# A decoder trunk kernel: the first projection's tile pairs by seven block products instead of eight, later weight tiles split where they are used

## The chip, the cores and the metric

The kernel runs on one core of a Trainium2 chip. The metric is the device time of one execution in microseconds (us). TensorE (PE) multiplies, VectorE (DVE) and ScalarE (ACT) work elementwise and can read PSUM, GpSimd (POOL) works elementwise on SBUF, and SyncE (SP) issues nearly all DMAs, in the order in which its program names them. Each engine runs its own program strictly in order, and waits on semaphores.

## The reference, cut to what matters

```python
h = layer_norm(x, ln0_g, ln0_b)                       # x: 2048 tokens x 1024
proj = einsum('btd,dc->btc', h, w_in[0])              # 1024 x 4096 weights
qa, ka, va, qb, kb, vb, gate = split(proj)            # 6 parts of 512 columns, gate 1024
ya = dilated_mixture(qa, ka, va, rel_bias)            # windows (128,1), (512,4), (2048,16)
yb = stick_breaking(qb, kb, vb)                       # causal, products of 1 - sigmoid
y  = concatenate([ya, yb]) * silu(gate)
h  = layer_norm(alpha * h + y @ w_out[0] + b_out[0])
```

All is float32. The kernel gets float32 accuracy out of TensorE's float32r by splitting each operand into a high and a low part and adding three products: high by high, high by low, low by high.

## The kernel before, in words

The projection's output is kept transposed: 32 weight tiles of 128 columns ("tiles"), each [1024, 128], by 4 chunks of 512 tokens. One group is one tile by one chunk: 8 steps over k, 3 matmuls of 128x512 each, 24 in all, into one PSUM bank. Tiles 0 to 19 are projected in `front_phase`, tiles 20 to 31 in `stick_phase` between the matmuls of the stick-breaking mixer.

`front_phase` (its nested functions named as in the code):

- x arrives in 16 tiles of 128 tokens. VectorE takes their moments (`moments`, L546 and L550), GpSimd the reciprocal root, and the tiles are normalised (`norm_first` on ScalarE, L502, for the first chunk, `normalise` on VectorE, L554, for the others). TensorE transposes them (`transposes`, L378), ScalarE applies gain and bias in PSUM (`normed`, L461) and writes the high part (L464), VectorE the low part (`low_h`, L565).
- The steps run over 4 chunks of 8 k. In each step TensorE does the products of the LEAD = 3 first tiles for this k, as the high and low parts come (`products`, L385), and then the transposes of two steps ahead. After these 12 groups come tiles 3 to 19, each over the 4 chunks: 68 groups with no waiting for x.
- A weight tile is loaded (`load_w`), its high part is written by ScalarE (`high_w`, L456) and its low part by VectorE (`low_w`, L559).
- Each finished bank is read twice: `first` on ScalarE writes the high part (or the sigmoid of the gate), `second` on VectorE the low part (or the product), into one of two `st` buffers, which SyncE stores (`store`). For the mixers' values ("vb", "va") the bank is first copied or turned into differences of neighbouring tokens (`shifted` and `out_of_acc`), transposed on TensorE (L407), and then written.
- Tiles 20 to 31 are also split here (`A_AT`: L539 on ScalarE, L642 on VectorE) and written to DRAM as high and low parts (`wa_d`).

`stick_phase`: 320 steps over heads, query and key blocks. A step has two score matmuls, a sigmoid in PSUM on ScalarE (L1097), a scan on VectorE (L1152), transposes (L1043), a high part (L1105) and a low part (L1160), and two value matmuls. `deal` writes out by fixed costs how many of the 1152 projection matmuls (48 groups of 24, `project`, L1074) follow each step. `load_wa` fetches high and low part of the tile, 512 KB each, when the group that held the slot is done. GpSimd adds the block ends and multiplies by the gate once per 512 queries (L1011, L1014), and otherwise waits. `dilated_phase` and the output projection follow, unchanged.

## Time and profile before

| | us |
|---|---|
| device time, three runs | 1632.99 median, 1631.93 to 1633.24 |
| the profiled execution | 1635.06, its span 1633.3, so 1.76 around it |
| front phase, first projection matmul to the stick phase's first | 18.59 to 493.5 |
| stick phase's last projection matmul | 1129.3 |
| busy: PE, DVE, ACT, POOL | 1598.9 (98%), 1112.2 (68%), 727.5 (45%), 382.1 (23%) |

The span runs from the first to the last instruction of one execution. A matmul's busy time overlaps that of the next; what a matmul costs is the distance from start to start. An engine's idle time before a group stands with what ended it. The chain of work that ended last is followed back from the last instruction: 88% of it is PE.

### The profile page before, as it was taken

To read this page: it belongs to the slowest core of one execution; us is meant where nothing else is said; L and a number is where in the kernel's file an instruction comes from. 1 tells how busy PE (TensorE), PEld (TensorE's weight loads), DVE (VectorE), ACT (ScalarE), POOL (GpSimd) and SP (SyncE) were. 2 spreads that over 40 slices of the span, in tenths; PEclk is the share of its full clock that TensorE was granted. 3 is DMA by queue.
4 is the path that set the end of the run, shared out by engine and by line. 5 is a ranking of instruction groups with operands and counts; after the bars stand their busy time and mean duration, and the time that the engine had idled before them with its cause. 6 is when DMAs were issued, how large, how long until landed. Compare 5 with 4: busy or idle time off the path is not lost.

```text
span 1633.3 us, 26457 instructions
## 1 busy us (share of the span) xinstructions
PE 1598.9 (98%) x9102; PEld 1376.3 (84%) x9102; DVE 1112.2 (68%) x2188; ACT 727.5 (45%) x1788; POOL 382.1 (23%) x236
## 2 busy tenths in 40 slices
PE   5999999999999999999999999999999999999997
PEld 4777888888888888888888888887999999987886
DVE  5731124322227888888888888888678787878888
ACT  5541113201224555555555555555677667641000
POOL 2200000000000111111111111012577778761232
PEclk9999999999999999999999999999999999999999
DMA  5434666645659564945485548532667777465542
GB/s 182 154 120 117 219 232 229 209 145 170 217 198 283 181 197 147 285 161 181 164 270 168 181 153 236 165 127 77 192 157 205 191 203 197 137 204 187 166 153 78
DMA packets 183052, 295.55 MB, mean 181 GB/s; under 512 B 51801, under 2 KB 108500, under 8 KB 178132
## 3 DMA queue, kind: packets, MB, share of 16 engines
q1 hardware_dynamic: 180756, 294.01, 58.1%
q8 instruction: 62, 1.02, 0.3%
q14 instruction: 58, 0.48, 0.1%
q10 hardware_dynamic: 2080, 0.01, 0.1%
q0 software_dynamic: 96, 0.04, 0.0%
HBM read 185.66 MB, written 104.01 MB: 177 GB/s over the span
## 4 chain that ended last, share of the span: by engine, by line
PE 88%; DVE 4%; DMA 3%; SPq 1%; POOL 1%; issue 1%; ACT 1%; DVEq 0%; ACTq 0%; POOLq 0%
PE proj L385 25%; PE proj_a L1074 16%; PE out_ps L1898 7%; PE wt_ps L1043 7%; PE oa_ps L1461 6%; PE z_ps L1033 4%; PE o_ps L1059 4%; PE z_ps L1032 4%; PE o_ps L1057 4%; PE pt_ps L1442 3%; PE s_ps L1433 3%; PE s_ps L1434 2%; SPq L1351 1%; DMA b_col<-in_ln_b 1%; PE vtp L407 1%
## 5 line engine op out<-in xcount | busy, mean ns | idle before, releaser
L1097 ACT ACTIVATE z_ps<-z_ps 128x512 f32<-128x512 f32 (+2 forms) x320 | 165.8, 518 | 277.1 <-PE z_ps L1033 276.9
L1152 DVE TENSOR_TENSOR_SCAN W<-z_ps,W,zeros 128x512 f32<-128x512 f32 x192 | 245.8, 1280 | 55.4 <-ACT z_ps L1097 55.0
L385 PE MATMUL proj<-h_hi,w_hi 128*128 128x512 f32 x608 | 243.9, 401 | 4.9 <-DVE h_lo L565 3.7
L385 PE MATMUL proj<-h_hi,w_lo 128*128 128x512 f32 x608 | 238.0, 391 | 0.0
L385 PE MATMUL proj<-h_lo,w_hi 128*128 128x512 f32 x608 | 237.4, 390 | 0.0
L1495 ACT ACTIVATE prob<-neg_s,rows 128x256 f32<-128x256 f32 (+1 forms) x384 | 173.6, 453 | 89.7 <-DVE rows L1542 89.0
L1160 DVE TENSOR_TENSOR WT_lo<-wt_ps,WT_hi 128x512 fp32r<-128x512 f32 (+1 forms) x320 | 187.7, 587 | 5.9 <-ACT WT_hi L1105 5.9
L1105 ACT ACTIVATE WT_hi<-wt_ps 128x512 fp32r<-128x512 f32 (+1 forms) x320 | 169.9, 531 | 10.8 <-PE wt_ps L1043 9.3
L1043 PE MATMUL wt_ps<-ident,W 128*128 128x128 f32 x1088 | 171.9, 273 | 0.1
L1542 DVE CUSTOM_DVE_ANT_0 neg_s<-s_ps,h_lo 128x256 f32<-128x256 f32 (+1 forms) x384 | 122.9, 363 | 63.9 <-PE s_ps L1434 54.5
L1011 POOL TENSOR_TENSOR y_sum<-y_sum,ends 64x512 f32<-64x512 f32 x32 | 33.1, 1033 | 565.0 <-DVE y_sum L1167 565.0
L1043 PEld LDWEIGHTS wt_ps<-ident,W 128*128 128x128 f32 x1088 | 133.0, 140 | 30.9 <-DVE WT_lo L1160 2.9
L1074 PE MATMUL proj_a<-h_lo,wa_hi 128*128 128x512 f32 x384 | 152.5, 397 | 0.0
L1461 PE MATMUL oa_ps<-va,PT 128*128 128x64 f32 x1200 | 151.7, 268 | 0.0
L1074 PE MATMUL proj_a<-h_hi,wa_hi 128*128 128x512 f32 x384 | 151.6, 395 | 0.0
L1074 PE MATMUL proj_a<-h_hi,wa_lo 128*128 128x512 f32 x384 | 151.3, 394 | 0.0
L1461 PEld LDWEIGHTS oa_ps<-va,PT 128*128 128x128 f32 x1200 | 146.8, 192 | 0.0
L1057 PE MATMUL o_ps<-WT_hi,dv 128*128 128x512 f32 (+1 forms) x320 | 141.4, 442 | 0.0
L385 PEld LDWEIGHTS proj<-h_hi,w_hi 128*128 128x128 f32 x608 | 114.7, 189 | 29.6 <-DVE h_lo L565 6.1
L385 PEld LDWEIGHTS proj<-h_hi,w_lo 128*128 128x128 f32 x608 | 114.5, 188 | 24.8
L385 PEld LDWEIGHTS proj<-h_lo,w_hi 128*128 128x128 f32 x608 | 114.9, 189 | 21.8
L1152 DVE TENSOR_TENSOR_SCAN W<-z_ps,ones_above 128x128 f32<-128x128 f32 (+3 forms) x128 | 104.4, 816 | 29.3 <-ACT z_ps L1097 27.7
(196 smaller groups left out, 3136.1 us busy)
## 6 DMA issues: line engine op xcount, KB each, us to landing
wa_hi<-wa_d SPq DMA_DIRECT2D x48, 512.0 KB, 3.7
wa_lo<-wa_d SPq DMA_DIRECT2D x48, 512.0 KB, 4.8
wa_d<-x_sb SPq DMA_DIRECT2D x24, 512.0 KB, 3.7
va_d<-st SPq DMA_DIRECT2D x48, 256.0 KB, 2.7
va<-va_d SPq DMA_DIRECT2D x12, 1024.0 KB, 8.5
w_raw<-in_w_tiles SPq DMA_DIRECT2D x18, 512.0 KB, 5.0
x_sb<-in_x SPq DMA_DIRECT2D x16, 512.0 KB, 5.5
qk_hi_d<-st SPq DMA_DIRECT2D x32, 256.0 KB, 2.6
```

The source lines that it names most:

```text
L385: last = pe.matmul(acc_of(n)[:], w[w_slot(t)][:, k, :], h[ch][:, k, :], start=(k, a) == (0, 0), stop=(k, a) == (KD - 1, 2))
L1043: last = pe.transpose(t_ps[n % T_SLOTS][:, i * P:(i + 1) * P], W[(QB * u + i) % W_SLOTS][:, j * P:(j + 1) * P], ident[:])
L1057: pe.matmul(o[:, cols], dv[h % 2][:, c * QB + j, :], WT_hi[n % PART_SLOTS][:, cols], start=c == g and j == 0, stop=False)
L1074: last = pe.matmul(acc[a % 2][:], wt[a % 2][:, k, :], ht[ch % 2][:, k, :], start=rest == 0, stop=rest == KD * 3 - 1)
L1097: act.activation(z_ps[n % Z_SLOTS][:, 0:width], z_ps[n % Z_SLOTS][:, 0:width], ACT.Sigmoid, scale=-SCALE).then_inc(w_done, 1)
L1105: act.activation(WT_hi[n % PART_SLOTS][:, cols], t_ps[n % T_SLOTS][:, cols], ACT.Copy) \
L1152: dve.tensor_tensor_scan(W[n % W_SLOTS][:, 0:width][:, ::-1], z_ps[n % Z_SLOTS][:, 0:width][:, ::-1], above[:, ::-1], first, ALU.mult, ALU ...
L1160: dve.tensor_tensor(WT_lo[n % PART_SLOTS][:, cols], t_ps[n % T_SLOTS][:, cols], WT_hi[n % PART_SLOTS][:, cols].bitcast(F32), ALU.subtract) ...
L1461: last = pe.matmul(out, PT[b % PART_SLOTS][:, w], v[c][:, idx - nk + 1 + kb, par * DH:(par + 1) * DH], start=(kb == 0), stop=(kb == nk - 1))
L1495: last = act.activation(prob[b % SCORE_SLOTS][:, col:col + nk * P], neg_s[b % NEG_SLOTS][:, col:col + nk * P], ACT.Exp, scale=-1.0, bias=r ...
L1542: last = dve.tensor_tensor_reduce(out=neg_s[b % NEG_SLOTS][:, col:col + nk * P], in0=s_ps[b % 2][:, col:col + nk * P], in1=bias[par][:, c, ...
L1898: last = pe.matmul(acc[(n % FIRST) * HALVES + half][:], y_of(y, n, k), wo(w, i)[:, cols], start=(i, a) == (0, 0), stop=(i, a) == (KD - 1, 2))
```

## The change

The first projection of tiles 4 to 19 is done in pairs: two tiles (a, b) by two chunks by two halves of k is a product of 2x2 blocks, A by B, where a block of A is one tile's half of k and a block of B one chunk's half of k. Seven block products of 4 k-steps (12 matmuls) take the place of eight. Their operands are blocks and sums of blocks: four sums of weights (S1 to S4, `weigh`) per pair and pass, four of activations (T1 to T4, `t1` to `t4`) per pass, all on VectorE, each split into high and low part. The seven results are added up on VectorE (`combine`, seven sums per pair) into four results in SBUF, after ScalarE has copied the first to SBUF (`copy_p1`). There are two passes, over chunks 0 and 1 and over chunks 2 and 3; each loads all 20 weight tiles. The first four tiles of each pass are done directly, step by step. Pairs of weight blocks live in a ring of nine half-tiles.

The differences of tokens for "vb" are now made on VectorE from the results in SBUF (`differences`), after the block products. At the passes' border the last pair's sums, x tiles of the next chunk and its normalisation run beside the last pair's products; the first two transposes of the new pass stand inside the seventh product.

The tiles 20 to 31 are no longer split in the front phase nor written to `wa_d`. In the stick phase one raw tile of 512 KB is loaded per group into two buffers, and GpSimd writes high and low part (`split_wa`). The chunks are taken there in the order 2, 3, 0, 1. The last result's high and low parts are written in the stick phase's step 1.

```diff
-    LEAD = 3
+HALF = KD // 2
+PASSES = 2
+LEAD = 4
+PAIRS = (W_TILES - LEAD) // 2
+PRODUCTS = 7
+RING = 9
+    A11, A12, S4, S2, S1, S3, A22 = range(PRODUCTS)
+    OPERAND = ((0, 0), (0, HALF), (1, HALF), (2, HALF), (2, 0), (3, 0), (3, HALF))
+    BANK = (0, 1, 2, 3, 0, 1, 3)
+    SPLIT_ORDER = (A11, A12, S4, S2, S1, A22, S3)
...
+            for p in range(PASSES):
...
+                        if r == (4 if i == 0 else 2) and i + 1 < PAIRS:
+                            sp.wait_ge(s_done, 4 * (PAIRS * p + i + 1))
+                            sp.wait_ge(w_split, block_split(p, i, A22))
+                            load_raw(i + 1)
...
+                            if i == PAIRS - 1 and r == 2:
+                                sp.wait_ge(w_split, block_split(0, PAIRS - 1, S3))
+                                for n in range(QB):
+                                    load_x(2 * QB + n)
...
+            def product(p, i, r):
+                pe.wait_ge(w_split, block_split(p, i, r))
+                product_bank(p, i, r)
...
+                for j in range(HALF):
+                    if i == 0 and r in T_OF:
+                        pe.wait_ge(t_lo_done, 4 * HALF * p + HALF * T_OF[r] + j + 1)
+                    if p + 1 < PASSES and i == PAIRS - 1 and r == PRODUCTS - 1 and j >= HALF - T_SLOTS:
+                        transposes(p + 1, j - (HALF - T_SLOTS))
+                    pe.matmul(bank[:], w_hi[:, ws + j, :], h_hi[h][:, first_k + j, :],
+                              start=j == 0, stop=False)
+                    pe.matmul(bank[:], w_hi[:, ws + j, :], h_lo[h][:, first_k + j, :], start=False, stop=False)
+                    last = pe.matmul(bank[:], w_lo[:, ws + j, :], h_hi[h][:, first_k + j, :], start=False, stop=j == HALF - 1)
+                last.then_inc(used, 1)
...
+                for i in range(PAIRS):
+                    last_of_pass = p + 1 < PASSES and i == PAIRS - 1
+                    for r in range(PRODUCTS):
+                        if r == 0 and i > 0:
+                            combine(p, i - 1, SUM21)
+                        if r == 2:
+                            combine(p, i, SUM11)
+                        if r == 4:
+                            combine(p, i, U2)
+                        if r == 5:
+                            combine(p, i, U4)
...
+                        if r == 6:
+                            combine(p, i, U3)
+                            combine(p, i, SUM22)
+                            combine(p, i, SUM12)
...
+                                if i == 1:
+                                    for which in SUM_ORDER:
+                                        weigh(p, 1, which)
+                                low_block(p, i, S4)
+                                low_block(p, i, S2)
...
+                        if last_of_pass:
+                            if r in (3, 4):
+                                moments(QB * 2 * (p + 1) + 2 * (r - 3))
+                                moments(QB * 2 * (p + 1) + 2 * (r - 3) + 1)
+                            if r in (2, 3, 5, 6):
+                                low_lead(p + 1, (2, 3, 5, 6).index(r))
...
             def load_wa(a):
                 if a >= 2:
-                    sp.wait_ge(a_done, a - 1)
-                for part, tile in enumerate((wa_hi, wa_lo)):
-                    sp.dma_start(tile[a % 2][:].bitcast(F32), wa_d[a % A_TILES, part]).then_inc(wa_loaded[a % 2], 16)
+                    sp.wait_ge(wa_split, a - 1)
+                sp.dma_start(wa_raw[a % 2][:], w_tiles[W_TILES + a % A_TILES]).then_inc(wa_loaded[a % 2], 16)
...
+            def split_wa(a):
+                pool.wait_ge(wa_loaded[a % 2], 16 * (a // 2 + 1))
+                if a >= 2:
+                    pool.wait_ge(a_done, a - 1)
+                pool.tensor_copy(wa_hi[a % 2][:], wa_raw[a % 2][:]).then_inc(wa_hi_done, 1)
+                pool.wait_ge(wa_hi_done, a + 1)
+                pool.tensor_tensor(wa_lo[a % 2][:], wa_raw[a % 2][:], wa_hi[a % 2][:].bitcast(F32),
+                                   ALU.subtract).then_inc(wa_split, 1)
...
                     if rest == 0:
-                        pe.wait_ge(wa_loaded[a % 2], 32 * (a // 2 + 1))
+                        pe.wait_ge(wa_split, a + 1)
```

## Rows read from the trace of the kernel before

**Rows 1.** the page's costliest groups, line 385: busy us, mean ns, idle

```profile
L385 PE MATMUL proj<-h_hi,w_hi 128*128 128x512 f32 x608 | 243.9, 401 | 4.9 <-DVE h_lo L565 3.7
```

**Rows 2.** two stretches: length, busy PE, PEld, DVE, ACT, POOL, clock, DMA share, GB/s

```profile
200.00:300.00 100.00, 100.00 (x469) 82.86 (x468) 30.88 (x55) 26.27 (x54) 0.00 (x0) 1.00 0.67 231
600.00:800.00 200.00, 200.00 (x1092) 168.06 (x1091) 173.08 (x224) 110.40 (x223) 23.16 (x20) 1.00 0.59 186
```

**Rows 3.** the chain that ended last, merged: start us, length us, what

```profile
405.97 5.47 PE proj L385 x24
411.44 0.44 PE vtp L407 x4
411.88 81.63 PE proj L385 x360
```

**Rows 4.** groups of instructions of the front phase: busy us, mean ns, idle before

```profile
L461 ACT ACTIVATE ln_tp<-ln_tp,b_col,g_col 128x512 f32<-128x512 f32 x32 | 24.0, 751 | 36.7 <-PE ln_tp L378 36.0 <-DMA b_col<-in_ln_b 0.7
L559 DVE TENSOR_TENSOR w_lo<-w_raw,w_hi 128x1024 fp32r<-128x1024 f32 x18 | 22.1, 1225 | 20.8 <-ACT w_hi L456 20.8
L565 DVE TENSOR_TENSOR h_lo<-ln_tp,h_hi 128x512 fp32r<-128x512 f32 x32 | 22.0, 688 | 31.2 <-ACT h_hi L464 31.2
L546 DVE BATCH_NORM_STATS2 stats<-x_sb 128x6 f32<-128x512 f32 x32 | 20.4, 678 | 5.5 <-DMA x_sb<-in_x 5.5
L464 ACT ACTIVATE h_hi<-ln_tp 128x512 fp32r<-128x512 f32 x32 | 19.1, 598 | 1.0
L456 ACT ACTIVATE w_hi<-w_raw 128x1024 fp32r<-128x1024 f32 x18 | 19.0, 1057 | 12.8 <-DMA w_raw<-in_w_tiles 10.9 <-PE proj L385 1.8
L554 DVE TENSOR_SCALAR x_sb<-x_sb,mv,rstd 128x1024 f32<-128x1024 f32 x12 | 9.3, 774 | 0.5 <-POOL rstd L356 0.5
L502 ACT ACTIVATE x_sb<-x_sb,shift,rstd 128x1024 f32<-128x1024 f32 x4 | 4.9, 1236 | 5.9 <-POOL shift L361 5.9
```

**Rows 5.** VectorE in order of time: start us, length us

```profile
43.66 0.68 DVE L585 TENSOR_TENSOR st<-proj,st 128x512 fp32r<-128x512 f32 x1
44.26 1.28 DVE L546 BATCH_NORM_STATS2 stats<-x_sb 128x6 f32<-128x512 f32 x2
45.57 0.21 DVE L550 BATCH_NORM_AGGREGATE mv<-stats 128x2 f32<-128x12 f32 x1
```

**Rows 6.** ScalarE and TensorE at the start, in order of time

```profile
16.43 0.75 ACT L461 ACTIVATE ln_tp<-ln_tp,b_col,g_col 128x512 f32<-128x512 f32 x1 [0.67 <-DMA b_col<-in_ln_b]
18.59 0.79 PE L385 MATMUL proj<-h_hi,w_hi 128*128 128x512 f32 x1 [1.70 <-DVE h_lo L565]
22.60 1.05 PE L378 MATMUL ln_tp<-ident,x_sb 128*128 128x128 f32 x4
```

**Rows 7.** DMA issues of two kinds: count, KB each, median us to landing

```profile
w_raw<-in_w_tiles SPq DMA_DIRECT2D x18, 512.0 KB, 5.0
x_sb<-in_x SPq DMA_DIRECT2D x16, 512.0 KB, 5.5
```

**Rows 8.** the same columns as rows 2, just after the stick phase

```profile
1144.00:1146.00 2.00, 1.85 (x9) 1.85 (x10) 1.62 (x9) 2.00 (x13) 0.00 (x0) 0.50 0.30 70
```

**Rows 9.** the stick phase's projection matmuls, last part: first and last start

```profile
L1074 PE MATMUL proj_a<-h_hi,wa_lo x384: 387/395/476, 493.8 to 1129.3; 128*128 128x512 f32 x192
```

**Rows 10.** GpSimd's groups in the whole run, those nearest to a tile split

```profile
L1624 POOL TENSOR_TENSOR y_pos<-y_pos,term 128x1024 f32<-128x1024 f32 x14 | 33.2, 2375 | 1.1
L1879 POOL TENSOR_TENSOR y_pos<-y_pos,term 128x1024 f32<-128x1024 f32 x2 | 6.7, 3326 | 0.2
L1721 POOL CAST h_hi<-rows 128x1024 fp32r<-128x1024 f32 x2 | 2.1, 1038 | 0.0
```

**Rows 11.** GpSimd and VectorE side by side late in the stick phase; VectorE's mean

```profile
1123.60 1.29 POOL L1014 TENSOR_TENSOR y_sum<-y_sum,gate 64x512 f32<-64x512 f32 x1
1124.37 1.28 DVE L1152 TENSOR_TENSOR_SCAN W<-z_ps,W,zeros 128x512 f32<-128x512 f32 x1 [0.26 <-ACT z_ps L1097]
L1152 DVE TENSOR_TENSOR_SCAN W<-z_ps,W,zeros 128x512 f32<-128x512 f32 x183 | 234.3, 1280 | 54.3 <-ACT z_ps L1097 54.0
```

More of the change, by code:

```diff
@@ L150, in front_phase, with result, early @@
             V_INDEX[n] = len(V_INDEX)
-    V_GROUPS = list(V_INDEX)
+    V_RESULTS = list(V_INDEX)
+    VB_TILES = KIND.count("vb")
+    VB_LAST = max(n for n, kind in enumerate(KIND) if kind == "vb")
     STORES = {"qk": 2, "gate": 1, "vb": 1, "va": 3}
-    VB_FIRST = next(n for n, kind in enumerate(KIND) if kind == "vb")
-    VB_LAST = max(n for n, kind in enumerate(KIND) if kind == "vb")
+    def result(p, i, c):
+        return PER_PASS * p + 2 * LEAD + 4 * i + c
+    def early(p, chunk, t):
+        return PER_PASS * p + LEAD * chunk + t
@@ new lines, in high_block @@
+            def high_block(p, i, r):
+                if r in (A11, A12, A22):
+                    act.wait_ge(raw_loaded, 32 * (PAIRS * p + i + 1))
+                    src = raw[r == A22][:, 0:HALF, :] if r == A11 else raw[r == A22][:, HALF:KD, :]
+                else:
+                    act.wait_ge(s_done, 4 * (PAIRS * p + i) + SUM_ORDER.index(r) + 1)
+                    src = sums[r].rearrange("p (k c) -> p k c", k=HALF)
+                if p > 0 or i > 0 or r != A11:
+                    act.wait_ge(used, emptied(p, 2 * LEAD + PRODUCTS * i + r))
+                act.activation(w_hi[:, w_block(p, 2 * LEAD + PRODUCTS * i + r), :], src, ACT.Copy).then_inc(w_hi_done, 1)
@@ new lines, in low_t, with combine @@
+            def low_t(p, j, which):
+                dve.wait_ge(t_hi_done, 4 * (HALF * p + j) + which + 1)
+                if which == T2_:
+                    dve.wait_ge(t24_done, 2 * (HALF * p + j) + 2)
+                tile, k = T_PLACE[which]
+                dve.tensor_tensor(h_lo[tile][:, k + j, :], full[tile - 2][:, k + j, :],
+                                  h_hi[tile][:, k + j, :].bitcast(F32), ALU.subtract).then_inc(t_lo_done, 1)
+            def combine(p, i, what):
+                f11, f21 = f_tile(p, i, C11), f_tile(p, i, C21)
+                f12, f22 = f_tile(p, i, C12), f_tile(p, i, C22)
+                r, before, old, a, new = {SUM11: (A12, None, (1, C11), p1, f11), U2: (S2, None, (2, C21), p1, f21),
+                                          U4: (S1, U2, (1, C12), f21, f12), U3: (S3, U4, None, f21, f21),
+                                          SUM22: (S3, U3, (1, C22), f12, f22), SUM12: (S4, SUM22, None, f12, f12),
+                                          SUM21: (A22, SUM12, None, f21, f21)}[what]
+                dve.wait_ge(used, made(p, i, r))
+                if before is None:
+                    dve.wait_ge(p1_copied, PAIRS * p + i + 1)
+                else:
+                    dve.wait_ge(sum_done, summed(p, i, before))
+                if old is not None and i >= old[0]:
+                    dve.wait_ge(second_done, result(p, i - old[0], old[1]) + 1)
+                dve.tensor_tensor(new, acc[BANK[r]][:], a, ALU.add).then_inc(sum_done, 1)
@@ L648, with __init__ @@
+            combine(PASSES - 1, PAIRS - 1, SUM21)
+            second(result(PASSES - 1, PAIRS - 1, C21))
+        return FrontEnd(m.semaphores, close, settle, last_first, last_second, (w_split, PASSES * (LEAD + PRODUCTS * PAIRS)), used,
+                        made, (sum_done, SUMS * PASSES * PAIRS), (vend_stored, 16),
+                        [(st_stored[slot], stored_by(len(RESULTS) - ST_SLOTS + slot)) for slot in range(ST_SLOTS)])
 class FrontEnd:
-    def __init__(self, spent, close, settle, second_done, groups, h_stored, wa_stored, wa_counts, w_split, w_tiles):
+    def __init__(self, spent, close, settle, last_first, last_second, weights_split, used, made, sums, vend_stored, stores):
@@ L1080, in _ @@
             pe.wait_ge(q_zeros_set, Q_SLOTS)
-            pe.wait_ge(front.second_done, front.groups)
+            pe.wait_ge(*front.sums)
             for s in range(STEPS + VALUES_LAG):
@@ L1184, in _ @@
                     scan(s)
+                if s == 1:
+                    front.last_second(dve)
+                if s == LOW_LAG:
+                    for landed, count in front.stores:
+                        dve.wait_ge(landed, count)
                 if 0 <= s - LOW_LAG < STEPS:
```

971 lines of the change are left out of this document (623 added, 348 removed).

## The prediction, written before the kernel was run

> **What bounds the kernel now.** I read the costliest groups of the page first, then the stretches by stage, then the chain. In the first projection's largest group of matmuls TensorE sat idle for 4.9 us in all [rows 1]; in the front phase VectorE is busy for 31 us of 100 and ScalarE for 26 while TensorE never stops, and in the stick phase VectorE is busy for 173 of 200, TensorE again for all of it [rows 2]. The chain shows what a matmul costs: 360 of them take 81.63 us, 0.2268 each, and four transposes take 0.44 [rows 3]. So the front phase is TensorE's count of matmuls by 0.2268, and the other engines have room. Whatever takes matmuls away there moves the end, until a wait of TensorE replaces them.
>
> **Products removed.** The 16 pair-passes (8 pairs, 2 passes) take 84 matmuls instead of 96: 192 fewer, by 0.2268 [rows 3]: -43.5 us. The direct groups and all transposes keep their counts.
>
> **Work added beside a pair.** One product is 12 x 0.2268 = 2.72 us, a pair 19.05. A 512-wide VectorE operation lasts 0.69 and the next starts 0.60 after it, or 0.03 after its end if it waits for it [rows 4, 5], so 0.72 in a dependent row. A pair has 7 sums, 4 weight sums, 7 low parts, 4 `second`: 22 x 0.60 and some six waits at 0.12, 13.9 us. A "vb" pair has four `differences` more, which I put at 0.9 (one wide operation, two narrow ones): 17.5 us against 19.05 + 4 x 0.44 = 20.8. ScalarE has 12 operations of 0.60 [rows 4], 7.2 us. Both fit, and the waits do too: the third bank's or slot's release always lies a product or more ahead. The nearest one is the raw tiles of the next pair. They are asked for once the low part of A22 is done, about 4.5 us into the pair, take 0.5 to 1 to issue and 5.0 to land [rows 7], are there at 10.5; four weight sums with two result sums and a `second` between, then the low part of the next A11, bring it to about 16; it is wanted at 19.05. Cover 3 us. I take 0 for the steady pairs; if the two tiles together land 4 us later, 14 pairs pay about 1.2 each, 17 us; a gain is excluded, since TensorE has no idle time there to give back.
>
> **Start of a pass, pairs 0 and 1.** Counted from the first product. Here the T low parts and the direct groups' `second` come on top: 33 VectorE operations in 19 us. Turn by turn, each result sum held until 0.3 after its product: turn 2 ends at 10.2, turn 3 at 12.6, turn 4 (U2, two T3 low parts, S3) at 15.0. The S3 product is wanted at 13.6: 1.4 us of waiting. Pair 1 then computes all four of its weight sums in its own turn 0, in a dependent row (2.9 us), behind six operations left from turn 6; ScalarE's high part of S4 0.6, VectorE's low part 0.7: S4 is ready at 27.8, wanted at 25.9: 1.9 us. Together 3.3 a pass, 6.6 us. Ends: 0, if VectorE gets its work a little earlier than I count it, and 12, if the step-by-step part before it (VectorE 22.9 us of the 24.6 that TensorE needs for 8 steps) also runs late.
>
> **Border of the passes.** In the last pair of pass 0 the four x tiles can be loaded only when the low part of S3 is done (4.9 us), since they lie over raw tiles and sums. First x tile 10.9 (0.5 issue, 5.5 landing [rows 7]). VectorE then has, in its order: two moments (1.44 each [rows 5]), the low part of a direct tile (1.13 from start to start, 1.225 long [rows 4]), U2, two moments: the last ends at 18.4. GpSimd's root (an estimate, 1.5), ScalarE's 1.24 [rows 4]: x is normalised at 21.1. TensorE wants it inside the seventh product, at 17.7, and everything behind in its program waits: 3.4 us. Then two sets of transposes and the rest of the product, to 23.5; VectorE is late with U4 and the chained U3, SUM22, SUM12 (22.8), ScalarE does `first` of that before the first step of the new pass (0.60, then 0.75 + 0.60), VectorE the low part: 25.8. Another 2.3. I take 5.7 us; ends 1 (x lands together and early) and 12.
>
> With TensorE stopped twice within 8 us its clock may fall. The trace has such a place: behind the stick phase, after some ten us of short matmuls with gaps, the granted clock stands at 0.50, 1.2 instead of 2.4 GHz [rows 8]; at the start nine matmuls took 4.01 us, 0.446 each [rows 6], half speed as well. Five us at half speed cost 2.4; ends 0 and 4. I take 2.4.
>
> The Trainium skill, "TensorE: Matmul & The Clock Gate" (HAM oscillation — how this bites in real kernels), describes a kernel in which TensorE waits for data between bursts of matmuls and begins every burst at the slow level. By it the border would pay after each of its two stops, and the upper end of 4 would be the value. The trace of before has no single stop of this length between matmuls, so it can't say.
>
> **Start of the kernel.** Four instead of three direct tiles, only the first split ahead. The first matmul is set by the vector that lands at 16.43 [rows 6], as before; the others' parts (1.06 on ScalarE, 1.225 on VectorE [rows 4]) come every 1.2 us, as three slow matmuls take 1.3. I take 0; ends -1 and 3.
>
> **Handover to the stick phase.** The first later tile is loaded once all blocks are split (7 us into the last pair) and SyncE has passed one store and four key loads: issued at 11.4, landed at 16.4. GpSimd's split: a cast of 1024 columns 1.04, a subtraction 2.38 [rows 10], 3.4 us: 19.8, wanted at 19.05. With semaphores 1.0 us. Low end 0; high end 3, by GpSimd's slowest such row, 3.33, and a cast twice as long.
>
> The Trainium skill, "SBUF — State Buffer" (two separate sides), says that a GpSimd operation reading SBUF and a VectorE operation with two SBUF inputs lock each other out for a whole instruction. VectorE's weight sums and weight low parts are such. By it the split would sit out a few of them, and the high end would be the right one. No row here shows the pair directly; 3.33 against 2.38 for one line's work in two stages [rows 10] is what it could look like.
>
> **Stick phase.** 48 groups in 635.5 us, 13.24 each [rows 9]; the plan's shortest is 6 steps where the mean is 6.7, 11.9 us. A split can start when the slot's group is over and must be done one group later: 3.4 (5.4 at most) in 11.9, with at most two operations like the one of 1.29 [rows 11] ahead. The raw tile is loaded a group earlier. GpSimd goes from 23 to about 74 us of 200, with nobody waiting. The DRAM traffic of the high and low parts falls by half; TensorE waits for none of it now. 0; ends 0 and the fourth rival below.
>
> **Sum.** -43.5 + 6.6 + 5.7 + 2.4 + 1.0 = -27.8 on a span of 1633.3: 1605.5. With 1.76 around it 1607.3 for such an execution; that one stood at 1635.06, 2.07 above the median of the runs, so the median becomes 1605.2. Forecast 1605, its own range 1598 to 1614.
>
> **Rivals.**
>
> 1. All waits hidden. The orders hold, x lands early: only 1 to 7 of the 15.7 us are left. 1590 to 1598. For it: VectorE is at 31 us of 100 [rows 2] and my margins at the pass start are 1 to 2 us. Against: the x tiles have no earlier place to land. 0.22.
>
> 2. VectorE's order sets the pace in the ordinary pairs as well, by late raw tiles or long sums: the 17 us above, or the high ends of two of the terms. 1614 to 1632. For it: 13.9 to 17.5 of 19 to 21 us of strictly ordered work with seven meeting points a pair, and SyncE's loads standing among waiting stores. 0.22.
>
> 3. No change, within 0.2% (1630 to 1636): nearly every product saved is given back. It needs 44 us of waits, over 2.5 in each pair, where the cover is 3. 0.03.
>
> 4. Slower: GpSimd's splits hold VectorE in the stick phase. Place: beside the scans. VectorE has 26.9 us of 200 free [rows 2]; the splits are 3.4 per 13.24 us, 51 of 200. If VectorE stood still for all of it, 24 us per 200 are missing, 77 over 636 us: 1682. It decides from 86 + 27.8 = 114 us of blocking, 2.4 per split. Against it: a scan that began while GpSimd's multiplication was running took 1.28, the mean of all [rows 11]. The lock just named would make this case, if a scan counted as having two SBUF inputs; by its words it has one, and the row agrees. Its neighbour, a split that is late for its group, needs 9 us where 5.4 is the worst row. 0.07.
>
> That the change doesn't do what it says (blocks of 4 k-steps cost more per matmul, more than 0.2268) has nothing for it in the trace: within a group and at its border the spacing is the same.
>
> **How the numbers follow.** Forecast 0.46, rivals 0.22, 0.22, 0.03, 0.07. A change of over 0.2% (3.3 us) is what a measurement can tell from none. Faster: 0.46 + 0.22 + 0.22 = 0.90; same 0.03; slower 0.07. The range 1592 to 1622 leaves out the lowest part of the first rival, the upper part of the second and the last two, about 0.2.
>
> **What would show it.** Right: 0.2268 a matmul inside the block products; 84 of them per pair in 19 to 21 us; TensorE's idle time in three places, before the products of S3 and S4 in pairs 0 and 1, inside the seventh product at the border with a granted clock of 0.5 behind it, and before the first projection matmul of the stick phase, whose length stays 635 to 640 us. Wrong: idle time before A11 or A12 in pairs 2 to 7 (rival 2), no stop over 2 us at the border (rival 1), scans longer than 1.28 or TensorE waiting for the later tiles' low parts (rival 4).

## The result, and the profile after

The changed kernel takes 1621.7 us (median of 12 executions, 1619.9 to 1637.4), the kernel before 1633.1 (12 executions, 1631.2 to 1638.7): ratio 0.9947, 95% interval 0.9925 to 0.9969 (the medians alone give 0.9930, inside it). Faster, but by 11.4 us of medians where 28 were forecast. The profiled execution has a span of 1619.1 us; it stood at 1633.3 before, so the spans differ by 14.2.

First the waits of TensorE in the front phase of the changed kernel, from the first projection matmul's wait on (waiting instruction, what it waited for, us in total, times, longest):

```profile
PE vtp L569 <- DVE x_odd L885: 7.0, 2, 5.2
PE proj L547 <- DVE w_lo L792: 6.5, 5, 2.1
PE ln_tp L494 <- ACT x_sb L676: 5.4, 1, 5.4
PE proj L547 <- DVE x_odd L868: 3.3, 3, 1.8
PE vtp L521 <- DVE h_lo L798: 2.4, 1, 2.4
PE ln_tp L494 <- DVE x_odd L776: 0.2, 1, 0.2
PE ln_tp L594 <- DMA lead_raw<-in_onehot: 0.2, 1, 0.2
```

Without the very first stop (2.4) that is 22.6 us, against 3.2 before: 4.9 less the first matmul's 1.7 [rows 1, 6]. One by one (start of the instruction, length, what, and in brackets the idle time ahead of it):

```profile
86.08 0.50 PE L547 MATMUL proj<-h_hi,w_hi 128*128 128x512 f32 x1 [1.10 <-DVE w_lo L792]
99.36 0.50 PE L547 MATMUL proj<-h_hi,w_hi 128*128 128x512 f32 x1 [2.10 <-DVE w_lo L792]
134.57 1.12 PE L569 MATMUL vtp<-ident,x_odd 128*128 128x128 f32 x4 [5.21 <-DVE x_odd L885]
229.77 0.47 PE L547 MATMUL proj<-h_hi,w_hi 128*128 128x512 f32 x1 [1.02 <-DVE x_odd L868]
246.16 0.47 PE L547 MATMUL proj<-h_hi,w_hi 128*128 128x512 f32 x1 [1.82 <-DVE x_odd L868]
253.22 1.11 PE L494 MATMUL ln_tp<-ident,x_sb 128*128 128x128 f32 x4 [5.44 <-ACT x_sb L676]
...
366.93 0.66 PE L569 MATMUL vtp<-ident,x_odd 128*128 128x128 f32 x4 [1.77 <-DVE x_odd L885]
...
499.53 0.30 PE L1459 MATMUL z_ps<-kb_both,qb_hi 128*128 128x128 f32 x1 [2.58 <-issue]
```

The first two are the products of S3 and S4 at the start of pass 0 (pass 1 has them at 323.55 and 336.54, 1.10 and 1.80 long), those at 246.16 and 253.22 are the border of the passes. Pairs are counted from 0 in each pass. The stop at 134.57, in pair 2 of pass 0, was in no term of the forecast, nor was the one at the same place of pass 1 (366.93), the one ahead of A12 in the last pair of pass 0 (229.77), or the one at 499.53, in the stick phase. What led to the first of these stands in the order of VectorE and of SyncE's queue:

```profile
119.33 0.46 SPq L384 DMA_DIRECT2D h_d<-h_hi  x1
119.83 0.46 SPq L384 DMA_DIRECT2D h_d<-h_lo  x1
122.28 1.65 SPq L379 DMA_DIRECT2D x_sb<-in_w_tiles  x2
...
132.36 0.69 DVE L835 TENSOR_TENSOR x_sb<-x_sb 128x512 f32<-128x512 f32 x1 [7.76 <-DMA x_sb<-in_w_tiles]
133.09 0.69 DVE L838 TENSOR_TENSOR x_sb<-x_sb 128x512 f32<-128x512 f32 x1
...
133.83 0.68 DVE L885 TENSOR_TENSOR x_odd<-x_odd 128x511 f32<-128x511 f32 x1
```

The next pair's raw tiles are asked for at 122.3, behind 2 MB of h stores issued 3 us earlier, and are there at 132.4, ten us later; the median landing of the tiles and of the h stores' low parts, from 112 to 140 us, is:

```profile
h_d<-h_lo SPq DMA_DIRECT2D x2, 1024.0 KB, 8.2
...
x_sb<-in_w_tiles SPq DMA_DIRECT2D x2, 512.0 KB, 8.7
```

VectorE stands for 7.76 us at the first weight sum (L835), and the differences (L885) that TensorE's transposes need are queued behind it, though their own input, a result sum, had been made before 124. In pass 1 the same pair has no h stores beside it and a stop all the same, a smaller one:

```profile
358.50 1.07 SPq L379 DMA_DIRECT2D x_sb<-in_w_tiles  x2
...
364.71 0.69 DVE L835 TENSOR_TENSOR x_sb<-x_sb 128x512 f32<-128x512 f32 x1 [3.89 <-DMA x_sb<-in_w_tiles]
```

TensorE's clock in pass 0 follows (length, busy PE, PEld, DVE, ACT, POOL, granted clock, DMA share, GB/s):

```profile
128.00:130.00 2.00, 1.36 (x6) 0.78 (x5) 0.00 (x0) 0.00 (x0) 0.00 (x0) 1.00 0.92 314
130.00:132.00 2.00, 0.00 (x0) 0.00 (x0) 0.00 (x0) 0.00 (x0) 0.00 (x0) 0.97 1.04 382
132.00:134.00 2.00, 0.00 (x0) 0.00 (x0) 1.60 (x5) 1.15 (x2) 0.00 (x0) 0.50 0.42 146
134.00:136.00 2.00, 1.43 (x6) 1.34 (x7) 1.97 (x4) 0.22 (x1) 0.00 (x0) 0.50 0.04 15
136.00:138.00 2.00, 2.00 (x6) 1.56 (x5) 2.00 (x4) 1.53 (x3) 0.00 (x0) 0.50 0.00 0
138.00:140.00 2.00, 2.00 (x9) 1.60 (x8) 0.90 (x3) 0.00 (x0) 0.00 (x0) 0.82 0.09 33
```

2.4 GHz until shortly before 132, 1.2 for nearly seven us, 2.4 again. "Lost clock" below is length times (1 - granted clock), here 3.4 us; of it 2.1 lie where TensorE had work. The border lost 3.4 as well, 2.5 of it on work, the stick phase's stop 1.7.

The stick phase's projection, first to last start, is 640.1 us for 635.5 [rows 9]; the splits and the scans beside them:

```profile
L1501 PE MATMUL proj_a<-h_hi,wa_lo x384: 387/395/628, 476.0 to 1116.1; 128*128 128x512 f32 x192
```

```profile
L1581 DVE TENSOR_TENSOR_SCAN W<-z_ps,W,zeros 128x512 f32<-128x512 f32 x192 | 245.8, 1280 | 55.4 <-ACT z_ps L1524 55.1
L1402 POOL CAST wa_hi<-wa_raw 128x1024 fp32r<-128x1024 f32 x48 | 49.9, 1039 | 499.7 <-PE proj_a L1501 296.5
L1404 POOL TENSOR_TENSOR wa_lo<-wa_raw,wa_hi 128x1024 fp32r<-128x1024 f32 x48 | 115.6, 2409 | 3.8
```

The scan's mean is 1280 ns as in [rows 11], a split 1.04 + 2.41 us.

### The profile page after: what moved, and what is told of

It is laid out like the page before. It is cut to its first block, busy times and chain, and to the rows that moved or that the text cites. A ratio compares the mean times of both kernels' runs of the same rounds, so it can differ in the third digit from the quotient of the medians.

```text
span 1619.1 us, 26946 instructions
## 1 busy us (share of the span) xinstructions
PE 1562.8 (97%) x8910; PEld 1341.8 (83%) x8910; DVE 1292.8 (80%) x2508; ACT 785.8 (49%) x1896; POOL 550.2 (34%) x340
## 4 chain that ended last, share of the span: by engine, by line
PE 65%; DVE 4%; DMA 3%; SPq 2%; issue 2%; POOL 1%; ACT 1%; DVEq 0%; POOLq 0%; ACTq 0%
PE proj_a L1501 16%; PE out_ps L2333 7%; PE wt_ps L1470 7%; PE oa_ps L1895 5%; PE z_ps L1460 4%; PE o_ps L1486 4%; PE z_ps L1459 4%; PE o_ps L1484 4%; PE pt_ps L1876 3%; PE s_ps L1867 2%; PE proj L550 2%; PE proj L547 2%; PE proj L549 2%; PE s_ps L1868 2%; SPq L1785 2%
## 5 line engine op out<-in xcount | busy, mean ns | idle before, releaser
L1581 DVE TENSOR_TENSOR_SCAN W<-z_ps,W,zeros 128x512 f32<-128x512 f32 x192 | 245.8, 1280 | 55.4 <-ACT z_ps L1524 55.1
L1402 POOL CAST wa_hi<-wa_raw 128x1024 fp32r<-128x1024 f32 x48 | 49.9, 1039 | 499.7 <-PE proj_a L1501 296.5
L547 PE MATMUL proj<-h_hi,w_hi 128*128 128x512 f32 x448 | 180.2, 402 | 9.8 <-DVE w_lo L792 6.5
L550 PE MATMUL proj<-h_hi,w_lo 128*128 128x512 f32 x448 | 175.9, 393 | 0.0
L549 PE MATMUL proj<-h_lo,w_hi 128*128 128x512 f32 x448 | 175.7, 392 | 0.0
L1459 PE MATMUL z_ps<-kb_both,qb_hi 128*128 128x512 f32 (+2 forms) x320 | 115.3, 360 | 2.8 <-issue 2.6
L1460 PE MATMUL z_ps<-kb_both,qb_lo 128*128 128x512 f32 (+2 forms) x320 | 117.1, 366 | 0.0
L1404 POOL TENSOR_TENSOR wa_lo<-wa_raw,wa_hi 128x1024 fp32r<-128x1024 f32 x48 | 115.6, 2409 | 3.8
```

The costliest lines, as they stand in the source:

```text
L547: pe.matmul(bank[:], w_hi[:, ws + j, :], h_hi[h][:, first_k + j, :], start=j == 0, stop=False)
L549: pe.matmul(bank[:], w_hi[:, ws + j, :], h_lo[h][:, first_k + j, :], start=False, stop=False)
L550: last = pe.matmul(bank[:], w_lo[:, ws + j, :], h_hi[h][:, first_k + j, :], start=False, stop=j == HALF - 1)
L1459: pe.matmul(z, q_hi2[group % Q_SLOTS][:, q], k_both[h % 2][:, k], start=True, stop=False)
L1460: pe.matmul(z, q_lo0[group % Q_SLOTS][:, q], k_both[h % 2][:, k], start=False, stop=True) \
L1581: dve.tensor_tensor_scan(W[n % W_SLOTS][:, 0:width][:, ::-1], z_ps[n % Z_SLOTS][:, 0:width][:, ::-1], above[:, ::-1], first, ALU.mult, ALU ...
```

## The experiments

Sixteen runs; ratios are to the kernel before on the same chip, with 95% intervals. Chips differ between groups, so variants are best compared within one.

**Does a product cost what the count says?** The product of S3 is computed twice, so a pair has 96 matmuls again.

```
                if r == S3:
                    ...the 12 matmuls of this product once more, start= as before, stop=False
```

> Every pair does its S3 product twice (12 more matmuls into the same bank, 192 in all, the count of the kernel before; the result is the same). It shows what the seventh-for-eighth exchange is worth inside the new order. Theory A (TensorE sets the pace, and the seven short stops of the changed kernel come from fixed latencies of VectorE and DMA): the front phase grows by 192 x 0.2275 = 43.7 us less what of the stops disappears behind the longer pairs, 5 to 10 us; the time stands 34 to 39 us above the changed kernel, about 1657. Rival (VectorE's amount of work sets the pace in all pairs): the added matmuls fill idle time, and it is less than 20 us longer, below 1641.

1654.8 us, ratio 1.0134 (1.0103 to 1.0166). The added 192 matmuls at 0.2268 are 43.5 us, the span grew by 33.4. The front phase grew by 28.8: 14.7 us went from it again, 12.3 of them stops (22.6 fell to 10.3). The stop ahead of S4 was gone, that at 134.57 was 2.55, the border's 4.4. The other 4.6 lie behind it, where this profile lost 10.2 us of clock and the changed kernel's 1.7. By the medians the run stands 33.1 above the changed kernel, a little under my 34 to 39. So the products removed were worth their full term, and the waits are what the shorter pair uncovered. The spacing says the same: in the last pair of pass 1 six products of 12 matmuls run from 456.32 to 472.64, 0.2267 us a matmul.

**The 5.21 us stop.** Two edits, either side of it: the stores moved away from the raw tiles, and the differences moved out from behind the weight sums.

```
-                            if i in (2, 3, 4) and r == 1:
+                            if i in (2, 3, 4) and r == 3:
```

> The stores of h in pairs 2, 3 and 4 are issued in turn 3, behind the next pair's raw tiles, instead of in turn 1, ahead of them. Theory A: the 5.2 us stop of TensorE before the first transposes of a vb pair in pass 0 comes from raw tiles that land late behind 2 MB of stores; it falls to 2 us or less and the half clock behind it goes: 5 to 7 us off the time. Rival (the raw tiles are asked for too late in any case): the stop stays at 4 us or more and the time is the same within 1 us.

```
+                            if PAIR_KIND[i] == "vb" and r == 3:
+                                differences(result(p, i, C11))
                             if i + 1 < PAIRS and r == 3:
                                 weigh(p, i + 1, S3)
```

(and the same call taken away behind `weigh`)

> VectorE makes the token differences of a vb pair's first result before the weight sums of the next pair, which wait for raw tiles. Theory A (the order behind a DMA wait is what stops TensorE): the 1.77 us stop in pass 1 goes; in pass 0 the transposes no longer wait, but the A22 product then waits for U2, which still stands behind the weight sums: 5.2 becomes 2.5 to 3. Together 4 to 5 us off. Rival (the DMA wait itself counts, wherever it stands): both stops only move to the next product, no change within 1 us.

Stores later: 1615.8, ratio 0.9889 (0.9861 to 0.9917), inside my 5 to 7 us off; the stop is 1.98, about what pass 1 has without any h stores (2.14 in this run). Differences first: 1618.0, ratio 0.9900 (0.9876 to 0.9925); 1.77 at 366.93 is gone, 5.21 has become 2.16 ahead of A22's product, since the weight sums are still late, and the handover waits 1.2. The saving is 3.7 us where I expected 4 to 5. Both halves of the chain are shown: late data, and a strict order that passes the lateness on to work that doesn't need it.

**The stick phase's 4.7 us.** The third group's queries stand in SyncE's program behind its wait for the front phase's last stores; here they are loaded ahead of it.

```
             front.close(sp, 2)
+            load_q(2)
             load_wa(2)
...
-            plan(4, load_q, 2)
```

> The queries of the third group are asked for before SyncE waits for the last stores of the front phase, not in step 4 of the stick phase. Theory A (the 2.6 us stop at the 13th score step is a load that sits behind the settling of the stores in SyncE's program): the stop goes, with the half clock after it, 4 to 5 us off; the stick phase from its first to its last projection matmul takes 636 us again instead of 640.7. Rival (the load is late because DMA is busy then): the stop stays, over 1.5 us.

1617.0, ratio 0.9917 (0.9890 to 0.9944). The stop is gone and the phase is as long as before the change, 635.8 us:

```profile
L1501 PE MATMUL proj_a<-h_hi,wa_hi x384: 387/393/501, 474.8 to 1110.6; 128*128 128x512 f32 x192
```

**The other stops.** At the border, U2 ahead of the moments and the transposes behind the seventh product:

```
-                        if r == 4:
+                        if r == (3 if last_of_pass else 4):
                             combine(p, i, U2)
```

(and the two sets of transposes moved from inside the seventh product to behind it)

> Border of the passes: U2 stands before the moments of the new x tiles on VectorE, and the two sets of transposes stand behind the seventh product instead of inside it. The x tiles still have to land where the raw weights were. Theory A (two separate delays: the wait for U2 is only an order, the wait for x is the load): the 1.8 us stop before the A22 product goes, one stop of 5 to 7 us before the transposes stays, since that end is set by the last moment; in all 2 to 3 us off. Rival (the x load sets everything behind it): the stop before the transposes grows by all that the other loses, no change within 1 us.

1624.2, ratio 0.9954 (0.9935 to 0.9972): no gain. The 1.82 is gone, but 5.2 and a new 1.66 (for the new pass's first low part of h) remain. This order doesn't shorten the chain from the x tiles to the first step; others were not tried alone.

The next pass's direct tiles asked for three products later, away from the value tiles' stores:

```
-                            if i == PAIRS - 2 and r == 3:
+                            if i == PAIRS - 2 and r == 6:
```

> The four direct weight tiles of pass 1 (2 MB) are asked for in turn 6 of pair 6, not in turn 3, where the threefold stores of the last va results follow them. Theory A (the stops of 1.0 and 0.35 us in pair 7 of pass 0 are ScalarE waiting for an st buffer whose stores sit behind those loads): both go, the border's stops stay, 1 to 2 us off. Rival (the va stores are late by themselves, three for each result): the stops stay within 0.5 us of what they were.

The three waits of VectorE's results at 229 to 246 us shrink to one of 0.33, and the front phase ends at 471.3 instead of 475.4; 0.9 and 0.7 of that are the stops at 134.57 and 366.93, shorter in this profile. The time doesn't show it: 1622.7, ratio 0.9931 (0.9911 to 0.9951). The part behind the stick phase had grown by 10.3 us, with 17.1 us of lost clock in it; see below.

Three orders at the start of a pass (low part of S3 ahead of two of T3's, three of the first pair's results written out a turn later, its last sum behind pair 1's weight sums), and all six edits together:

> At the start of a pass: the low part of the S3 block stands before two low parts of T3; the first pair's results are written out one turn later each, and its last sum SUM21 stands behind the four weight sums of pair 1. No work is taken away. Theory A (the stops of 1.1 and 2.1 us in each pass are the fixed order of VectorE, as the prediction counted them): the first goes, the second falls to about 0.9, in both passes, 4 to 5 us off. Rival (VectorE has too much work there whatever the order): the stops move to the next products of pair 1, within 1 us of the same time.

> All six reorderings together (stores of h later, differences first, third queries early, border order, direct tiles later, pass start order). Theory A (the stops are separate and each cost its length and some half clock): about 20 us below the changed kernel, 1600 to 1604. Rival (most of the stops are one shortage of VectorE or of DMA that moves on): above 1608.

1624.8, ratio 0.9941 (0.9922 to 0.9959), no gain where I expected 4 to 5 us, and 1617.8, ratio 0.9894 (0.9869 to 0.9918), far from the 1600 to 1604 that I expected of the six. The S3 and S4 stops are shorter (0.3 to 0.65 and 1.15), but A22 of pair 1 in pass 1 waits 2.16 where it was 0.45, and TensorE stops 3.24 us at 112.90 for the load of the one-hot rows, with 5.1 us of lost clock. SyncE asked for them at 106.86 instead of 103.86, behind a store of the first pair that now comes a turn later, and TensorE was there 0.9 us earlier:

```profile
112.90 2.72 PE L594 MATMUL ln_tp<-lead_raw,rb 33*8 33x384 f32 x4 [3.24 <-DMA lead_raw<-in_onehot]
```

Two mistakes in one expectation: the orders brought stops of their own (that they move on is what both rivals said), and I left out the lost clock behind the stick phase, which in these two profiles was 10.2 us where the changed kernel's had 1.7. With all six edits the two executions at the highest mean clock, 0.992, took 1610.0 and 1610.1.

**Together, and with TensorE kept busy.** The three edits that gained alone; then matmuls that nobody reads in the waits. They take no wait away, so they separate the stop from the clock.

```
                 if p == 1 and s == 0:
                     ...waits for the bank
+                    for _ in range(22):
+                        pe.matmul(tp[0][:], h_hi[3][:, HALF, 0:P], h_hi[3][:, HALF, :], start=True, stop=True)
                 if s == 0:
                     pe.wait_ge(x_first_done, QB * (p + 1))
```

(and, in the run without the three edits, 21 more of the kind ahead of the first value tile's transposes)

> The three edits that each gained when alone, together: h stored two turns later, the differences ahead of the next pair's weight sums, the third group's queries loaded ahead of the stick phase. Theory A (each stop of TensorE is a term of its own, and each takes a stretch at the lower clock with it): the 5.21 us stop and its 3.4 us of lost clock, pass 1's 1.77 and the stick phase's 2.58 with its 1.7 are gone, of which the median should show about 12: 1609 us, 1606 to 1612. Rival (what one stop gives back the next wait takes): 1614 or more, no better than the best of the three alone.

> The changed kernel, with matmuls whose result nobody reads put where TensorE otherwise stands still: 22 of 0.227 us (5.0 us) ahead of the next pass's first transposes, and 21 (4.8 us) ahead of the first value tile's transposes. They need nothing that is late and take no wait away; only TensorE isn't idle. Theory A (the clock's fall is a cost of its own, beside the stop): the granted clock stays at 1.00 behind both, 3.4 us of lost clock each come back, less what VectorE's and ScalarE's work there would hold up anyway: 1615 to 1619 us against 1621.7. Rival B (the slow stretch lies beside waits for other engines and costs nothing): 1620 to 1624. If the extra matmuls outlast the waits it would be up to 2 us more.

> The three edits of f1_three, and the 22 extra matmuls at the border of the passes. Theory A: f1_three less about 3 us, 1606 us (1603 to 1609), and nowhere ahead of the stick phase's end a stretch at half clock longer than 2 us. Rival B: as f1_three.

> The changed kernel as it is, on the same chip as the three others, for a base line and for its scatter. Theory A: median 1621 to 1623; its executions lie at mean granted clocks of 0.981 to 0.992, and a run's span is longer by what it lost in clock, 5 us for 0.006 and about 14 for 0.011. Rival: spans don't follow the clock.

| kernel, one chip | median us | ratio (95%) | front ends | lost clock ahead of 1090 us |
| --- | --- | --- | --- | --- |
| changed kernel again | 1623.2 | 0.9926 (0.9900 to 0.9952) | 476.7 | 10.2 |
| extra matmuls in two waits | 1619.6 | 0.9908 (0.9884 to 0.9932) | 474.8 | 3.4 |
| three edits | 1609.3 | 0.9852 (0.9826 to 0.9878) | 467.3 | 3.4 |
| three edits, 22 extra matmuls at the border | 1605.8 | 0.9830 (0.9806 to 0.9855) | 465.9 | 1.7 |

The three edits give 14 us together, as I expected (1609) and as much as the three alone (5.9, 3.7, 4.7): each of these stops is a term of its own. The changed kernel's executions at clocks of 0.993 and 0.994 have spans of 1617.3 to 1618.4, those at 0.986 and 0.987 1624.3 to 1625.4: the span follows the clock. With the waits filled the clock holds at 2.4 GHz where it had been 1.2; this is the same stretch as above and the border's, in the kernel with both waits filled:

```profile
132.00:134.00 2.00, 2.00 (x11) 1.65 (x10) 0.72 (x2) 0.75 (x2) 0.00 (x0) 1.00 0.73 260
134.00:136.00 2.00, 1.54 (x10) 1.04 (x9) 2.00 (x6) 0.40 (x1) 0.00 (x0) 1.00 0.12 45
136.00:138.00 2.00, 2.00 (x11) 1.64 (x10) 1.97 (x4) 1.24 (x3) 0.00 (x0) 1.00 0.00 0
...
252.00:254.00 2.00, 1.56 (x12) 1.36 (x12) 1.16 (x2) 2.00 (x4) 0.00 (x0) 1.00 0.01 4
254.00:256.00 2.00, 0.96 (x7) 0.49 (x5) 1.91 (x3) 1.94 (x4) 0.00 (x0) 1.00 0.00 0
```

The price of the fall itself is smaller than the clock that is lost: 3.6 us for both places by the medians (1.9 by the front phase's end in the two profiles), though 6.8 us of clock came back. Behind the border a wait for the first low part now shows (1.04), which the slow matmuls had covered. In the kernel with the three edits the front phase ends 1.4 us earlier by the filling: 2.5 of slow work back, 1.04 of wait more. The medians say 3.5 there, but the intervals of filled and unfilled overlap in both comparisons, so 1.4 to 1.9 is what the profiles show and 3.5 what the medians suggest. Theory A holds in kind, near the weak end of what it gave.

**What was still open: the fourth edit's gain, and the S3 stop.**

> f3_three_warm with the next pass's direct tiles asked for three products later, in place of before the raw tiles of the last pair. Theory A (the loads of the direct tiles stood ahead of the stores of the value tiles and the raw tiles on the queues, and each late piece stopped TensorE by itself): the stops of 1.4, 0.35 and 1.8 us at 222 to 239 us shrink to 0.3 in all, the first projection ends 3 us earlier, 1602.5 us (1601 to 1604.5). Rival (the late stage only moves the stops into the border of the passes): 1605 to 1607.

> The changed kernel with the low part of S3 in pair 0 ahead of the two low parts of T3's last tiles, nothing else. Theory A (the S3 stop is two low parts too many ahead of it, the S4 stop the dependent row of pair 1's weight sums): the 1.10 stop goes in both passes and the 2.1 stop stays, 2 us less: 1620 us (1618.5 to 1622) against 1621.7 and 1623.2. Rival (VectorE is simply 1.1 us short of work done by then): the stop moves to the products that read T3 or to S4, no change.

The fourth edit does its work (front phase ends at 461.9, 4.0 us earlier), and the time is 1610.4, ratio 0.9857 (0.9838 to 0.9875), missing my 1602.5. The low part of S3 moved alone: 1622.3, ratio 0.9944 (0.9927 to 0.9960); its stop falls from 1.10 to 0.55 and S4's grows from 2.1 to 2.34 and from 1.80 to 2.37, in all nothing. Up to then VectorE has more work than time in either order: the rival.

Where the 4 us went shows behind the stick phase, in the fourth edit's kernel:

```profile
1110.00:1120.00 10.00, 9.08 (x51) 8.73 (x50) 6.21 (x39) 7.66 (x37) 4.07 (x3) 0.66 0.49 154
1120.00:1130.00 10.00, 10.00 (x48) 10.00 (x48) 3.88 (x15) 3.77 (x13) 0.00 (x0) 0.50 1.02 221
1130.00:1140.00 10.00, 10.00 (x47) 10.00 (x47) 3.61 (x15) 3.68 (x13) 7.40 (x2) 0.50 0.87 310
```

1.2 GHz for 27 us, while TensorE is busy all the time, behind stops of 0.50, 0.38 and 0.55 us. The changed kernel and its variants have them there; before the change they are 0.50, 0.28 and 0.27, and the slow stretch cost 3.4 us of clock [rows 8]. Two more kernels: ten short transposes of the identity laid into those three stops, and the fourth edit's kernel unchanged once more.

```
+                if in_place and b == 2:
+                    for _ in range(3):
+                        pe.transpose(t_ps[1][:, 0:P], ident[:], ident[:])
                 pe.wait_ge(min_done, at(it, STEPS, b + 1))
...three more ahead of the first score, four ahead of the first exp_done wait (the copy_done wait now ahead of them)
```

> g1_four_warm, with three, three and four 128x128 transposes of the identity (about 0.11 to 0.16 us each, nobody reads them) where TensorE stands still for 0.50, 0.38 and 0.55 us behind the stick phase. Theory A (the long slow stretch of up to 34 us is set off by these short stops): it is gone or short in nearly all executions, mean clock at least 0.994, 1602.5 us (1600.5 to 1604.5). Rival (it is set off by something else, the many short matmuls there for one): mean clocks of 0.988 to 0.990 in most executions, 1608 to 1612.

> g1_four_warm again. If its long slow stretch belongs to the kernel, its executions lie at 0.988 to 0.990 again, 1608 to 1612 us; if it is drawn anew in each execution, whatever the kernel, about half of them lie at 0.995 and above, 1602 to 1606.

With the stops filled: 1601.4 us (1599.1 to 1602.9), ratio 0.9798 (0.9772 to 0.9825), the best version of this study, 32 us below the kernel before. Without: 1603.9 (1601.3 to 1612.4), ratio 0.9825 (0.9796 to 0.9853). The mean granted clocks of their executions, with the spans:

```
filled  0.999 1597.1 | 0.998 1598.9 | 0.998 1599.5 | 0.998 1600.2 | 0.998 1601.0
again   0.998 1599.3 | 0.998 1599.5 | 0.996 1601.9 | 0.996 1602.1 | 0.991 1604.8 | 0.988 1610.5
first   0.995 1603.6 | 0.990 1607.7 | 0.988 1608.4 | 0.988 1609.0 | 0.988 1610.6
```

By their clocks the same kernel had four long slow stretches in five executions ("first", on another chip) and then one or two in six: it is drawn anew in each execution. Filled, none in five. "Filled" and "again" ran on one chip, their intervals overlap, and the profiled execution of "again" has the stops (0.53, 0.38, 0.54) with no slow stretch behind them, so the stops alone don't bring it about. That filling them prevents it is likely and not shown, and whether the chip has a part in four of five against one or two of six is open. The same stretch in the profiles of "again" and of "filled":

```profile
1110.00:1120.00 10.00, 9.08 (x67) 8.37 (x66) 6.94 (x43) 7.92 (x37) 4.11 (x3) 1.00 0.46 149
...
1110.00:1120.00 10.00, 9.78 (x73) 8.96 (x72) 7.09 (x44) 7.70 (x38) 4.04 (x3) 1.00 0.51 161
1120.00:1130.00 10.00, 10.00 (x65) 9.86 (x65) 5.38 (x21) 6.16 (x22) 0.00 (x0) 1.00 1.01 218
```

## Why the prediction was wrong

The sum by its own steps, on the spans:

| step | forecast | measured | from |
| --- | --- | --- | --- |
| products removed | -43.5 | -43.5 | 192 by 0.2267, the spacing inside the block products; the repeated product agrees |
| starts of the passes (S3, S4) | +6.6 | +6.1 | 1.10 + 2.10 + 1.10 + 1.80 |
| border of the passes | +5.7 | +7.3 | 1.82 + 5.44 |
| half clock there | +2.4 | +2.5 | windows 252 to 260 |
| handover | +1.0 | +0.3 | the split ended at 475.35 |
| steady pairs | 0 | +10.9 | 5.21 + 1.77 + 1.02 + 0.35 + 0.45, and 2.1 of half clock |
| stick phase | 0 | +4.7 | 640.1 or 640.2 against 635.5 |
| waits of before that went | 0 | -2.8 | 3.2 before, 0.4 left |
| start, and all behind the stick phase | 0 | -0.8 | +0.2, -1.0 |
| sum | -27.8 | -15.3 | the spans: -14.2; 1.1 not assigned |

**The step that failed** is the steady pairs' cover: "about 4.5 us into the pair, take 0.5 to 1 to issue and 5.0 to land [rows 7], are there at 10.5", and from it "Cover 3 us. I take 0 for the steady pairs". Two things in it were wrong.

The first is the place. The 3 us are counted to the next pair's A11. TensorE met the late tiles earlier, at the transposes of the "vb" differences, which were due 13.8 us into pair 2. From the tiles' arrival to these transposes it took 2.2 us, two weight sums and the differences. So by the forecast's own 10.5 the cover there is about 1 us (an estimate from these rows). The order that I had counted as safe ("the third bank's or slot's release always lies a product or more ahead") put the differences behind the weight sums. I looked for what VectorE needs from TensorE and SyncE, and not for what else is queued behind the instruction that waits.

The second is the size. In pairs 3 to 6 of both passes the tiles were asked for 5.4 us into the pair and VectorE went on 4.6 to 6.0 later, near the sum, and TensorE didn't wait for them. In pair 2 they were asked for at 6.7 (pass 0) and 7.3 (pass 1), as SyncE waited 1.9 and 2.2 us for VectorE's low part of A22, and were there at 16.8 and 13.5. The 16.8 has the landing near ten us behind 2 MB of h stores in it, for which I had taken the 5.0 of before, a median over all tiles. These are the 5.21 and the 1.77.

The second rival named late raw tiles and priced them: two tiles 4 us late, "14 pairs pay about 1.2 each". The mechanism is that rival's, the pattern is not: two pairs of 14 have a stop over 1.5 us, and 11 us are paid in place of 17. Of its sign, idle time ahead of A11 or A12 in pairs 2 to 7, only the 1.02 at 229.77 is there, and that one went when the direct tiles were asked for later. The result lies in its 1614 to 1632, above my 1598 to 1614 and just inside the wide range of 1592 to 1622.

**The second zero**, the stick phase, was wrong by 4.7 us, and by no rival of mine. I had counted the splits' cover and the scans (both right), but not SyncE's wait for the front phase's last stores. Before, the last of them was issued within 2 us of the stick phase's first projection matmul; now, with the last sums behind the last product, it is issued at 483.57, 8.2 us in. The third group's queries queued behind it were asked for at 490.61, 15.2 us in (before 12.0, at 505.45), and were late once.

**The border** was 1.6 us larger in sum, but made of other parts. The forecast had 3.4 for x and 2.3 behind it. Measured are 1.82 ahead of the seventh product, for U2, which stands on VectorE behind moments that waited for x and was in no term; 5.44 for x; and nothing behind, where the slow matmuls covered a wait of 1.04. The x tiles were asked for 10.6 us into the pair, not at 4.9: VectorE had waited 4.94 us for a value tile's store buffer, so that the low part of S3 was done 9.6 us in, and one more store stood ahead of them on SyncE. They landed 4.3 after, less than the 5.5 counted. The last root took 2.4, from 249.53 to 251.89, where I had 1.5:

```profile
236.48 1.88 SPq L372 DMA_DIRECT2D x_sb<-in_x  x4
...
240.78 1.29 DVE L768 BATCH_NORM_STATS2 stats<-x_sb 128x6 f32<-128x512 f32 x2 [2.36 <-DMA x_sb<-in_x]
...
248.02 0.57 POOL L452 TENSOR_TENSOR rstd<-rstd,neg_half 128x1 f32<-128x1 f32 x1
...
250.00 1.55 POOL L452 TENSOR_TENSOR rstd<-rstd,neg_half 128x1 f32<-128x1 f32 x1
```

The fourth rival (scans held by the splits) is refuted by the scan's unchanged 1280 ns; a split's subtraction, 2409 on the mean, is near the fast one of [rows 10] as well. At the border the two stops of 1.8 and 5.4 us had one fall between them, during the second, so the upper end of 4, which needed a fall at each stop, was not reached.

The median was off by 16.5 us, the span by 13.6. The other 2.9 are the choice of execution: the profile of before stood 2.0 us above its median, that of after 0.7 below. Executions differ by their clock: the changed kernel's lie at means of 0.986 to 0.992 with spans of 1618 to 1624, and at 0.981 and 0.982 with 1635.5 and 1630.3. In the profiles the part that varies most is the slow stretch behind the stick phase; for executions without a profile that is an inference.

## What to carry to other kernels

- A landing time is a property of the moment. Take it from the transfers issued beside the same stores, and where the trace of before has none at that moment, let the cover be the bound and not the answer.
- When an engine's program is in strict order, ask of every instruction that waits what stands behind it and doesn't need what it waits for. Two lines moved here (the differences, the queries) were worth 3.7 and 4.7 us by their medians, a third (the stores) 5.9.
- Count a cover to whatever is needed first of all that stands behind the waiting instruction, and not only to the reader of the late data.
- A stop of the bounding engine may cost its length and then the clock. Matmuls that nobody reads, laid into a wait that can't be removed, kept the clock up at the border. The medians moved by 3.5 us there and by 2.5 behind the stick phase, each with overlapping intervals, and behind the stick phase the unfilled kernel often has no slow stretch either.

## What was not expected of the hardware

Three of the root's operations on one column, 0.23, 0.57 and 0.19 us elsewhere, took 1.08 (at 244.41), 1.55 (at 250.00) and 0.71 (at 248.73) where VectorE had an operation with two SBUF inputs running at the same time: a weight low part from 244.24 to 245.41 and from 249.91 to 251.12, a `second` from 248.76 to 249.40. One beside VectorE's moments took its 0.23 (at 247.54), and the scans beside GpSimd's splits kept their 1280 ns. The Trainium skill, "SBUF — State Buffer" (two separate sides), has such an operation of VectorE and a GpSimd one that reads SBUF lock each other out for a whole instruction; these rows agree with it: each of the three ends 0.04 to 0.43 us behind the VectorE operation. No experiment here isolates it.

After nearly equal stops (0.50, 0.38, 0.55 us) the clock stood at 1.2 GHz not at all, for 3 us or for up to 34 us, in profiles of kernels that are the same from there on, with TensorE busy throughout. The Trainium skill, "TensorE: Matmul & The Clock Gate" (A second HAM failure mode: psum-queue depth-cycling), says that frequent small idle times between groups of matmuls can let the clock change levels; that the filled stops gave clocks of 0.998 and above agrees, and the unfilled profile without a slow stretch shows that they need not. Why it sometimes stays low so long is open.
